# Up projections of two feed-forward layers: low and high activations side by side in one 512-column product

**Trace summary.** The page is one execution under the profiler, slowest core; times in us unless marked ns, Lnnn a source line. Parts: engine busy times, 40 slices in busy tenths (PEclk is TensorE's granted clock), DMA queues, the critical chain, the costliest instruction groups (busy, mean ns, idle before and its releaser), DMA issues.

```text
span 1399.9 us, 19232 instructions
## 1 busy us (share of the span) xinstructions
PE 1186.8 (85%) x8218; PEld 868.8 (62%) x8218; DVE 593.1 (42%) x971; ACT 436.0 (31%) x689; POOL 22.6 (2%) x45
## 2 busy tenths in 40 slices
PE   6999989999999999999999999898664745647477
PEld 6998756699887787589988777654321312213132
DVE  5688413576643675366644548833100101001011
ACT  4653320344433585354433431543010000000001
POOL 4000000000000000000000000000000000000000
PEclk9999999999999999999999999999787868878699
DMA  8352669355554555145554624777999999999997
GB/s 274 132 205 97 211 214 360 128 181 181 189 207 174 204 180 180 61 162 185 185 190 151 228 88 152 270 297 299 426 427 430 427 428 428 429 427 431 427 422 281
DMA packets 103052, 362.98 MB, mean 259 GB/s; under 512 B 7844, under 2 KB 13296, under 8 KB 92096
## 3 DMA queue, kind: packets, MB, share of 16 engines
q1 hardware_dynamic: 100736, 357.64, 66.2%
q0 software_dynamic: 2096, 4.17, 1.1%
q10 hardware_dynamic: 144, 0.07, 0.0%
HBM read 360.81 MB, written 1.05 MB: 258 GB/s over the span
## 4 chain that ended last, share of the span: by engine, by line
PE 61%; DMA 22%; DVE 5%; issue 2%; ACT 2%; SPq 1%; DVEq 0%; ACTq 0%
PE bank L935 33%; DMA arena<-in_exp_w 20%; PE bank L637 8%; PE bank L1049 3%; PE bank L907 3%; PE bank L917 2%; PE bank L1242 2%; PE bank L874 2%; PE bank L1589 1%; DMA ring<-in_exp_w 1%; SPq L2843 1%; PE bank L1259 1%; PE bank L1273 1%; PE bank L1287 1%; PE bank L1456 1%
## 5 line engine op out<-in xcount | busy, mean ns | idle before, releaser
L637 PE MATMUL bank<-arena 128*32 128x512 f32 x880 | 187.2, 676 | 69.6 <-DMA arena<-in_exp_w 69.6
L1740 DVE TENSOR_TENSOR low_w<-ring,split_high 128x2048 fp32r<-128x2048 f32 x84 | 189.6, 2288 | 104.3 <-ACT split_high L2438 104.2
L935 PE MATMUL bank<-turned_high,low_w 128*128 128x256 f32 x720 | 204.6, 284 | 0.0
L2438 ACT ACTIVATE split_high<-ring 128x2048 fp32r<-128x2048 f32 x84 | 157.8, 1917 | 136.5 <-DMA ring<-in_w_down 67.7
L637 PE MATMUL bank<-ring,arena 128*32 128x512 f32 x528 | 98.1, 721 | 82.0 <-DMA arena<-in_exp_w 80.9
L935 PE MATMUL bank<-turned_high,split_high 128*128 128x256 f32 x512 | 145.9, 285 | 3.0 <-DVE turned_low L1755 3.0
L935 PE MATMUL bank<-turned_low,split_high 128*128 128x256 f32 x512 | 144.9, 283 | 0.0
L935 PEld LDWEIGHTS bank<-turned_high,low_w 128*128 128x128 f32 x720 | 139.1, 193 | 0.0
L637 PEld LDWEIGHTS bank<-arena 128*32 128x32 f32 x880 | 47.7, 123 | 128.8 <-issue 128.6
L789 DVE TENSOR_TENSOR arena<-arena,bank 128x512 f32<-128x512 f32 x8 | 5.5, 687 | 271.1 <-PE bank L637 243.2
L637 PEld LDWEIGHTS bank<-ring,arena 128*32 128x32 f32 x528 | 27.2, 129 | 148.5 <-issue 147.4
(11 more groups left out here) (469 smaller groups left out, 1924.2 us busy)
## 6 DMA issues: line engine op xcount, KB each, us to landing
arena<-in_exp_w SPq DMA_DIRECT2D x51, 2048.0 KB, 23.6
ring<-in_exp_w SPq DMA_DIRECT2D x33, 2048.0 KB, 19.1
ring<-in_w_up SPq DMA_DIRECT2D x16, 2048.0 KB, 9.0
ring<-in_w_down SPq DMA_DIRECT2D x16, 2048.0 KB, 7.8
ring<-in_mod_w SPq DMA_DIRECT2D x12, 2048.0 KB, 8.5
arena<-in_exp_w SPq DMA_DIRECT2D x33, 512.0 KB, 13.8
ring<-in_w_in_ar SPq DMA_DIRECT2D x6, 2048.0 KB, 8.2
ring<-in_w_qkv SPq DMA_DIRECT2D x6, 2048.0 KB, 7.9
```

Of the source, the lines that this page charges most:

```text
L637: last = nc.tensor.matmul(mb[bank][strip(e), :], act[:, k, strip(e)], w[e][:, k, cols], start=(k == 0), stop=(k == n_k - 1), skip_group_ch ...
L935: last = mm(dst, *pair, start=(start and i == 0), stop=(stop and i == 2))
L1740: v.tensor_tensor(low_of(name, s), half_of(slot(name), name, s), high_of(name, s).bitcast(F32), ALU.subtract).then_inc(sem("split_low"), 1)
L2438: nc.scalar.activation(high_of(name, s), half_of(slot(name), name, s), ACT.Copy)\
```

**Starting point.**

| | before |
|---|---|
| time, median of 3 runs (range) | 1401.24 us (1400.96 to 1411.74) |
| span of the profiled execution | 1399.9 us |
| PE busy | 1186.8 us (85%) |
| DVE busy | 593.1 us (42%) |
| ACT busy | 436.0 us (31%) |
| HBM read | 360.81 MB |

**Reference program.**

```python
def first_block(x, p, attn_norm, mlp_norm, w_in_ar, w_out_ar, hgrn_lb, hgrn_onorm,
...
        h = rms_norm(x, mlp_norm[l])
        x = x + jnp.square(jax.nn.relu(h @ w_up[l])) @ w_down[l]
```

**Change tried.** The low and the high parts of the activations, which lie one after the other in memory, are taken as one moving operand of 2 x 256 columns. For each 128-feature column and each k-step one product of the high weight writes 512 columns of a bank (the left half high x low, the right half high x high), and one of the low weight with the high activations adds 256 columns to the right half. A column so has a bank of its own. ScalarE copies the left halves of two banks to the buffer, VectorE adds the right halves to it, then takes ReLU and square in one operation; ScalarE copies the high part, and VectorE subtracts for the low part in its next turn. The loops of ScalarE and VectorE go by half units (16 turns a layer) in place of units, and each splits one weight half in a turn. Three semaphores elsewhere in the kernel are merged into one.

```diff
@@ -507,7 +507,9 @@
         split_buffers, split_buffers_in = (
             [as_parts(f"split_high_{tag}{i}", arena_at + p_ * 4096, HALF) for i, p_ in enumerate(pages)]
             for tag, pages in (("", (16, 18, 21, 23)), ("in", (19, 21, 23, 25))))
-        turned_high, turned_low = as_parts("turned_high", xn_at, KC * S), as_parts("turned_low", hT_at, KC * S)
+        assert xn_at == hT_at + 4 * KC * S
+        turned_parts = as_parts("turned_parts", hT_at, 2 * KC * S)
+        turned_low, turned_high = turned_parts[:, 0:KC * S], turned_parts[:, KC * S:2 * KC * S]
         half_read = {}
...
+            def both_parts(bank, w_high, w_low, k):
+
+                low_and_high = blocks(turned_parts, 2)[:, :, k * S:(k + 1) * S]
+                high = turned_high[:, k * S:(k + 1) * S]
+
+                def by_high():
+                    return mm(blocks(bank.ap, 2), w_high, low_and_high, start=(k == 0), stop=(k == KC - 1),
+                              skip_group_check=True)
+
+                def by_low():
+                    return mm(bank.ap[:, S:2 * S], w_low, high, start=False, stop=False, skip_group_check=True)
+
+                if k == 0:
+                    by_high()
+                    return by_low()
+                by_low()
+                return by_high()
+
+            def split_up(name):
+
+                for s in range(2):
+                    high, low_ = half_ready(name, s)
+                    for i in range(2):
+                        m = slice(i * P, (i + 1) * P)
+                        bank = banks.take(pe, *name, 2 * s + i)
+                        for k in range(KC):
+                            last = both_parts(bank, high[:, k, m], low_[:, k, m], k)
+                        last.then_inc(bank.full, 1)
+                    half_read[(name, s)] = (bank.full, bank.use + 1)
+                read_by(bank, *name)
...
-            def split_first(name, tag, turned_as, between):
-
-                pair = [banks.take(pe, *tag, s) for s in range(2)]
+            def split_first(name, turned_as, between):
+
+                opened = {}
 
                 def column(s, i, ks):
                     high, low_ = half_ready(name, s)
                     m = slice(i * P, (i + 1) * P)
+                    if ks[0] == 0:
+                        opened[(s, i)] = banks.take(pe, *name, 2 * s + i)
                     for k in ks:
-                        a = slice(k * S, (k + 1) * S)
                         if i == 0 and s == 0 and k % 2 == 0:
                             banks.wait_read(pe, *turned_as, k // 2)
-                        last = three_passes(pair[s].ap[:, i * S:(i + 1) * S], high[:, k, m], low_[:, k, m],
-                                            turned_high[:, a], turned_low[:, a], True, k == 0, k == KC - 1)
-                    return last
+                        last = both_parts(opened[(s, i)], high[:, k, m], low_[:, k, m], k)
+                    if ks[-1] == KC - 1:
+                        last.then_inc(opened[(s, i)].full, 1)
 
                 for s in range(2):
                     column(s, 0, range(4))
@@ -985,9 +1019,9 @@
                 for s in range(2):
                     column(s, 0, range(4, KC))
                 for s in range(2):
-                    column(s, 1, range(KC)).then_inc(pair[s].full, 1)
-                    half_read[(name, s)] = (pair[s].full, pair[s].use + 1)
-                read_by(pair[1], *name)
+                    column(s, 1, range(KC))
+                    half_read[(name, s)] = (opened[(s, 1)].full, opened[(s, 1)].use + 1)
+                read_by(opened[(1, 1)], *name)
...
-                split_first(("up", l, 0), ("up", l, 0), ("h_mlp", l), turn_late)
+                split_first(("up", l, 0), ("h_mlp", l), turn_late)
                 for c in range(1, 8):
-                    split_features(("up", l, c), ("up", l, c))
+                    split_up(("up", l, c))
...
             def feed_forward(l):
-                for c in range(8):
-                    if c < 7:
-                        split_low("up", l, c + 1)
-                    else:
-                        split_low("down", l, 0, 0)
-                    if c == 0:
+                def hidden_low(n):
+                    cols = slice(2 * n * S, 2 * (n + 1) * S)
+                    dve.wait_ge(sem("act_high"), 16 * l + n + 1)
+                    v.tensor_tensor(act_low(2 * n * S, 2 * S), relu[:, n % 4, :], actT_high[:, cols].bitcast(F32),
+                                    ALU.subtract).then_inc(sem("act_ready"), 1)
+
+                for n in range(16):
+                    c, i = n // 2, n % 2
+                    split_low(*(("up", l, c + 1) if c < 7 else ("down", l, 0, 0)), halves=(i,))
+                    if n == 0:
                         scales(2 if l == 0 else 4)
                         step(v.tensor_tensor(rstd2, rstd, rstd, ALU.mult))
-                    for i in range(2):
-                        banks.wait_read(dve, "up", l, c, i)
-                        buf = relu[:, (2 * c + i) % 4, :]
-                        chunk = 4 * c + 2 * i
-                        cols = slice(chunk * S, (chunk + 2) * S)
-                        step(v.tensor_tensor(buf, buf, buf, ALU.mult))
-                        step(v.tensor_copy(actT_high[:, cols], buf))
-                        v.tensor_tensor(act_low(chunk * S, 2 * S), buf, actT_high[:, cols].bitcast(F32), ALU.subtract)\
-                            .then_inc(sem("act_ready"), 1)
+                    else:
+                        hidden_low(n - 1)
+                    for m in (2 * i, 2 * i + 1):
+                        bank = banks.read(dve, "up", l, c, m)
+                        part = relu[:, n % 4, (m % 2) * S:(m % 2 + 1) * S]
+                        dve.wait_ge(sem("up_taken"), 32 * l + 4 * c + m + 1)
+                        v.tensor_tensor(part, part, bank.ap[:, S:2 * S], ALU.add).then_inc(bank.freed, 1)
+                        banks.wait_read(dve, "up", l, c, m)
+                    buf = relu[:, n % 4, :]
+                    v.scalar_tensor_tensor(buf, buf, 0.0, buf, ALU.max, ALU.mult).then_inc(sem("act_squared"), 1)
+                    dve.wait_ge(sem("act_squared"), 16 * l + n + 1)
+                hidden_low(15)
...
                     for t in range(NT):
                         banks.wait_read(act, "w_out" if l == 0 else "w_o", n, t)
                 norm(2 if l == 0 else 4, blocks(page(8, 2), NT))
-                for c in range(8):
-                    if c < 7:
-                        split_high("up", l, c + 1)
-                    else:
-                        split_high("down", l, 0, 0)
-                    for i in range(2):
-                        n = 2 * c + i
-                        if n >= 4 or l:
-                            act.wait_ge(sem("act_ready"), 16 * l + n - 3)
-                        evacuate(relu[:, n % 4, :], ACT.Relu, "up", l, c, i)
+                for n in range(16):
+                    c, i = n // 2, n % 2
+                    split_high(*(("up", l, c + 1) if c < 7 else ("down", l, 0, 0)), halves=(i,))
+                    if n >= 4 or l:
+                        act.wait_ge(sem("act_ready"), 16 * l + n - 3)
+                    for m in (2 * i, 2 * i + 1):
+                        bank = banks.read(act, "up", l, c, m)
+                        s.activation(relu[:, n % 4, (m % 2) * S:(m % 2 + 1) * S], bank.ap[:, 0:S], ACT.Copy)\
+                            .then_inc(sem("up_taken"), 1)
+                    act.wait_ge(sem("act_squared"), 16 * l + n + 1)
+                    s.activation(actT_high[:, 2 * n * S:2 * (n + 1) * S], relu[:, n % 4, :], ACT.Copy)\
+                        .then_inc(sem("act_high"), 1)
```

More of the change, by code:

```diff
@@ L2200, in _ @@
             dve.wait_ge(sem("rms_root"), 5)
-            v.reciprocal(rstd, rstd).then_inc(sem("in2_scale"), 1)
-            dve.wait_ge(sem("in2_scale"), 1)
+            v.reciprocal(rstd, rstd).then_inc(sem("scales_ready"), 1)
+            dve.wait_ge(sem("scales_ready"), 2)
             v.tensor_scalar(xn3[:, 0, :], x3[:, 0, :], rstd[:, 0:1], None, ALU.mult).then_inc(sem("normed"), 1)
@@ L2243, in _ @@
             dve.wait_ge(sem("latent_root"), 1)
-            v.reciprocal(cs, cs).then_inc(sem("latent_scale"), 1)
-            dve.wait_ge(sem("latent_scale"), 1)
+            v.reciprocal(cs, cs).then_inc(sem("scales_ready"), 1)
+            dve.wait_ge(sem("scales_ready"), 3)
             banks.wait_read(dve, "pool", 0)
@@ L2335, in _ @@
             dve.wait_ge(sem("rms_root"), 6)
-            v.reciprocal(rstd, rstd).then_inc(sem("rstd_ready"), 1)
-            dve.wait_ge(sem("rstd_ready"), 1)
+            v.reciprocal(rstd, rstd).then_inc(sem("scales_ready"), 1)
+            dve.wait_ge(sem("scales_ready"), 4)
             for t in range(NT):
@@ L2708, in _ @@
             s.activation(rstd, ssq2, ACT.Sqrt, scale=1.0 / D, bias=eps_col).then_inc(sem("rms_root"), 1)
-            act.wait_ge(sem("in2_scale"), 1)
```

(5 more changed lines are left out.)

**After the run.** The kernel now needs 2.7% more time.

| | before | after |
|---|---|---|
| time, median of 6 runs (range) | 1402.84 us (1400.96 to 1411.74) | 1439.98 us (1434.79 to 1447.35) |
| ratio after to before, 95% interval | | 1.0267, 1.0243 to 1.0292 |
| span of the profiled execution | 1399.9 us | 1438.1 us |
| PE / DVE / ACT busy | 1186.8 / 593.1 / 436.0 us | 1192.4 / 604.8 / 454.3 us |

The account below looks back on a forecast made before the run. The prediction took mutual waiting of ScalarE and VectorE, some 7.0 us a turn, not TensorE, to pace the up stage. About 18 us lost in each of two layers gave 1401.2 + 36 = 1437 us, range 1424 to 1448.

Parts of the forecast that it names:

- a ring between ScalarE and VectorE: Up stage: seven operations of ScalarE and VectorE wait for one another, sum 6.9 us a turn, some 7.0 with handovers.
- 18 us in each layer: Down stage's first half starts near 375 instead of 360.5, last turns add some 3 us; nothing behind gives it back.
- The saving of TensorE: Up stages: 0.226 us replaces 0.240 in each of 512 steps; by TensorE alone 7 us would go.
- The other side: Up stage: operations overlap until a turn fits into 5.5 us, TensorE stays ahead, about 1394 us; no separate chance given.

**Why the prediction was right.**

It forecast 1437 us, between 1424 and 1448; 1440.0 was measured. The kernel became slower because ScalarE and VectorE wait for each other in each of the 16 turns of an up stage: the operations of that ring take 6.98 us a turn, and TensorE, which needs about 5.6 us for the products of a turn, waits for it. The steps of the forecast, one by one:

- **The main cause: a ring between ScalarE and VectorE, right.** The new loops make ScalarE wait for the square of a turn before it may split the next weight half, while VectorE must make the low part of that half before it can add and square the next turn. Seven operations of two engines so follow one another. The forecast summed them to 6.9 us, some 7.0 with the handovers; the trace shows 6.98 in turn after turn, and a wait of TensorE of 1.1 us a turn that is ended by the low weight. The agreement to 0.02 us owes something to luck: one by one the seven last 7.06 us in the trace after, 0.14 more than forecast, while the gaps between them (0.17 in all) and the overlaps on one engine (0.25 in all) together shorten the ring by 0.08, where the forecast had added about as much for the handovers. The ring is shown by runs, too: with ScalarE splitting the next half before it waits for the square, and nothing else changed, the kernel took 1399.1 us in place of 1440.0, and TensorE had no idle time in the 60 us of the up stage looked at. With one operation moved out of the ring, which shortened a turn by 0.67 us, and none taken away, it took 1418.1 us.
- **18 us in each layer, kept to the end: right.** The forecast was about 14.5 us by the time TensorE begins the down stage, and some 3 more for the last turns. Counted from the same operation of ScalarE before and after, TensorE began the down stage of layer 0 14.7 us later, and the layer ended 17.8 us later; layer 1 lost 19.0. The queue that loads the weights does not make up for it: in layer 0 it waited 175.7 us for TensorE's reads before and 182.9 after (250 to 460 us). The expert stage, where the DMA engines are busy for 0.98 of the time before and 0.97 after, took 438 us as before from a start 37.6 us later.
- **The saving of TensorE, 7 us if it alone counted: right in kind, a little too large.** The term was 512 steps at 0.240 - 0.346 + 0.120 = 0.014 us each, from the paces of runs of one kind of product. A 512-column and a 256-column product in turn take 5.59/16 = 0.350 us on average and not 0.346; with the ring open the wide product was worth 1404.5 - 1399.1 = 5.4 us. In the changed kernel it is worth nothing: with two products of 256 columns in its place the time was 1439.6 us.
- **The other side, 1394 us if a turn fitted into TensorE's time: wrong for the change as written**, since each operation of the ring waits for the one before it, and the overlaps on one engine are under 0.1 us each. It is near what the opened ring gives, 1399.1 us, 0.3% below the kernel before (ratio 0.9969).

The Trainium skill, on the page Perfetto Trace Analysis in the section Optimization Strategy, says that the same gap repeating on the engine that should be full can mean too few buffers for the next tile. The gap of 1.1 us here repeats each turn, but the trace names the low weights as what ended it, and it went with the buffers and banks left as they were, by order alone. The Trainium skill advises in the same section to find the instruction whose semaphore ends the gap and to let it start sooner. That is what splitting the weight ahead of the wait did; it took 40.8 us off the changed kernel.

The Trainium skill, on the page TensorE: Matmul & The Clock Gate in the section Back-to-back issue gap, lists 262 cycles for 256 columns and 518 for 512, as the gap of a matmul by itself. An estimate from that page at 2.4 GHz makes a wide product 6 cycles, 2.5 ns, shorter than two narrow ones, 1.3 us for 512 steps. The runs here show 5.4 us, so the measurement stands.

**What to carry to other kernels.**

When work of one stage is shared between two engines, each of which does its operations in the order written, follow the waits around. If each engine, within one turn, waits for the other before it may begin what the other needs for the next turn, then the turn takes the sum of the operations of both engines that lie on this ring, however low their busy shares are. Compare that sum with the turn of the engine that should be full (here 6.98 against 5.6 us). The cure here was order, not less work: put what the other engine needs next ahead of the wait on it, as ScalarE's weight split, and the saving on the full engine then counts.

**What the runs showed of the hardware.**

- The pace of products does not add up exactly: 0.226 us for one of 512 columns among its like and 0.120 for one of 256 among its like, but 0.350 us on average for the two in turn (5.59 us for 16 pairs). What makes the difference is not shown.
- TensorE's granted clock stayed at 1.00 (2.4 GHz) through the up and down stages of both layers after the change, although TensorE was busy for only 51.44 of 60 us in the stretch of the up stage looked at; the time lost in the two layers is waiting alone, and nothing of it a lower clock.
